# The gates' chunks of a two-layer decoder step in a folded form: one product of 512 columns for the rest and the rounded head

## The edit

The 32 gate chunks of each layer are summed by `folded` in place of `product`. Per k tile that is five matmuls (512, 264, 264, 264 and 256 columns) in place of six (three of 256, three of 264). The first 256 columns of the PSUM slot then hold the rest's sum for the first 256 tokens, apart from the sum for those tokens beside them. VectorE takes the chunk out in four steps: it copies the rest's sum out, scales the last 264 tokens, adds the two sums of the first 256, and scales those; the last step gives the signal `acc_out`.

```diff
-VEC_STEPS, ACT_STEPS, POOL_STEPS = 315, 157, 4
+VEC_STEPS, ACT_STEPS, POOL_STEPS = 411, 157, 4
...
+                        elif isinstance(kind, tuple):
+                            t = tiles[0] % 4
+                            for k in range(KD):
+                                w = slice(k * P, k * P + P)
+                                ins = folded(slot_of(n), whi[:, t, w], wlo[:, t, w], xs[:, k], k == 0, k == KD - 1)
                         else:
...
-                            out_of(n, gt[:, c % 4])
+                            head, tail, out = gt[:, c % 4, 0:TA], gt[:, c % 4, TA:T], acc_of(slot_of(n))
+                            dve.wait_ge(s["acc_done"], at("acc_done", layer) + n + 1)
+                            rest = st(nc.vector.tensor_copy(head, rest_of(slot_of(n))))
+                            tt(tail, out[:, TA:T], rstd[:, TA:T], ALU.mult)
+                            st.need(rest)
+                            st.need(tt(head, out[:, 0:TA], head, ALU.add))
+                            tt(head, head, rstd[:, 0:TA], ALU.mult, "acc_out")
```

## What the kernel has to compute

```python
def trunk_layer(x, ...):                       # two layers; T = 512 prompt + 8 decode tokens
    xn = rms_norm(x, norm_mix)
    proj = xn @ w_in                           # (T, 1024) @ (1024, 8976); the last 4096 columns are the gates
    ... four mixers give o_a, o_b, o_c, o_d, 512 channels each
    branch_d = jnp.einsum('blrc,rcd->blrd', branches, w_branch)
    g = jax.nn.sigmoid(gates.reshape(B, L, N_BRANCH, D_MODEL))
    merged = jnp.einsum('blrd,blrd->bld', g, branch_d)
    x = x + merged @ w_out
    ... SwiGLU channel mixer
```

## Baseline

| | busy us | share of the span | instructions |
|---|---|---|---|
| TensorE, matmuls | 1970.1 | 99% | 15320 |
| TensorE, weight loads | 1882.8 | 94% | 15320 |
| VectorE | 1315.9 | 66% | 2165 |
| ScalarE | 793.0 | 40% | 1235 |
| GpSimd | 154.2 | 8% | 116 |

### Profiler output for the unedited kernel

How to read it: one execution, slowest core, us unless ns; L and a number is a source line. 1 busy time by engine, 2 the same in 40 slices (tenths; PEclk the granted TensorE clock), 3 DMA queues, 4 the chain that set the end, 5 groups by cost and what they waited for, 6 DMA issues and landing times.

```text
span 1996.8 us, 36949 instructions
## 1 busy us (share of the span) xinstructions
PE 1970.1 (99%) x15320; PEld 1882.8 (94%) x15320; DVE 1315.9 (66%) x2165; ACT 793.0 (40%) x1235; POOL 154.2 (8%) x116
## 2 busy tenths in 40 slices
PE   7999999999999999999999999999999999999998
PEld 7999999999999999999999999999999999999998
DVE  5978689745557664466658777886464666644667
ACT  5533423645433432233235244246454333322332
POOL 0000000211112000000300000002120110000003
PEclk9999999999999999999999999999999999999999
DMA  6332123223322222222432312231223222223223
GB/s 254 97 108 85 64 96 107 88 75 106 128 85 94 97 79 95 100 85 82 146 126 96 109 65 85 96 107 67 94 97 139 85 85 104 75 95 106 84 83 129
DMA packets 38288, 199.45 MB, mean 100 GB/s; under 512 B 9298, under 2 KB 10450, under 8 KB 19664
## 3 DMA queue, kind: packets, MB, share of 16 engines
q1 hardware_dynamic: 29376, 180.03, 25.6%
q10 hardware_dynamic: 8784, 17.57, 2.5%
HBM read 187.42 MB, written 12.29 MB: 100 GB/s over the span
## 4 chain that ended last, share of the span: by engine, by line
PE 94%; DVE 4%; ACT 2%; issue 1%; DMA 0%; DVEq 0%
PE acc L632 46%; PE acc L652 14%; PE acc L655 7%; PE acc L654 7%; PE acc L658 7%; PE acc L647 7%; PE m L750 1%; ACT tmp L1039 1%; PE m L737 1%; PE m L673 1%; PE m L693 0%; PE acc L931 0%; PE m L836 0%; PE m L824 0%; PE m L758 0%
## 5 line engine op out<-in xcount | busy, mean ns | idle before, releaser
L632 PE MATMUL acc<-xs,whi 128*128 128x256 f32 (+1 forms) x4480 | 722.9, 284 | 0.0
L632 PEld LDWEIGHTS acc<-xs,whi 128*128 128x128 f32 x4480 | 618.1, 189 | 0.0
L632 PE MATMUL acc<-xs,wlo 128*128 128x256 f32 x2240 | 459.9, 287 | 12.7 <-DVE xs L1377 10.0
L1060 ACT ACTIVATE whi<-raw 128x1024 fp32r<-128x1024 f32 (+2 forms) x340 | 329.8, 998 | 233.3 <-PE acc L658 105.5
L1396 DVE TENSOR_TENSOR wlo<-raw,whi 128x1024 fp32r<-128x1024 f32 (+2 forms) x340 | 402.4, 1192 | 22.6 <-ACT whi L1060 22.3
L632 PEld LDWEIGHTS acc<-xs,wlo 128*128 128x128 f32 x2240 | 349.8, 189 | 24.6 <-DVE wlo L1361 10.0
L652 PE MATMUL acc<-xs,whi 128*128 128x512 f32 x704 | 277.1, 394 | 0.0
L1039 ACT ACTIVATE gt<-gt 128x520 f32<-128x520 f32 x226 | 144.3, 638 | 189.1 <-DVE gt L1387 184.2
L655 PE MATMUL acc<-xs,whi 128*128 128x264 f32 x704 | 200.2, 284 | 0.0
L654 PE MATMUL acc<-xs,whi 128*128 128x264 f32 x704 | 200.1, 284 | 0.0
L658 PE MATMUL acc<-xs,wlo 128*128 128x264 f32 x704 | 199.4, 283 | 0.0
(11 more groups left out here) (249 smaller groups left out, 2963.1 us busy)
## 6 DMA issues: line engine op xcount, KB each, us to landing
raw<-in_wt SPq DMA_DIRECT2D x142, 1024.0 KB, 4.7
raw<-in_wt SPq DMA_DIRECT2D x16, 768.0 KB, 4.1
raw<-in_wt SPq DMA_DIRECT2D x16, 640.0 KB, 3.9
x<-yt ACTq DMA_DIRECT2D x2, 2080.0 KB, 9.2
yt<-x ACTq DMA_DIRECT2D x16, 260.0 KB, 2.1
x<-in_xt SPq DMA_DIRECT2D x4, 520.0 KB, 6.9
yt<-in_xt SPq DMA_DIRECT2D x1, 2080.0 KB, 17.2
s<-in_gs ACTq DMA_DIRECT2D x4, 512.0 KB, 3.6
```

Of the source, the lines that this page charges most:

```text
L632: ins = nc.tensor.matmul(out[:, part], a, of_part, start=first and n == 0, stop=last and n == 2)
L1060: nc.scalar.activation(whi[:, ts, 0:length], raw[:, e, off:off + length], ACT.Copy)\
```

## Measured

The edit hardly moved the run time (+0.32%).

The changed kernel takes 2004.27 us (median of 9 runs, 2003.5 to 2006.42) against 1997.93 us for the kernel before on the same chip: 6.3 us more, a ratio of 1.0032 with a 95% interval of 1.0022 to 1.0042. It is slower, and not "no real difference".

A forecast was written before the change was run, and what follows sets the result against it. The prediction took TensorE, busy for 99% of the span and paced by columns, as the bound; 1997.75 - 2.1 for dropped matmuls + 2.0 where VectorE is late + 2.0 at the first gates gave about 2000 us, range 1995.5 to 2007.

The forecast's parts named there:

- no real difference: Whole kernel: forecast of about 2000 us against 1997.75, a time within 0.2% of the kernel before; chance 0.54.
- the dropped matmul: TensorE, gate chunks: one matmul of six fewer saves some 4 ns for each of 512 k tiles, about 2.1 us.
- VectorE's chain of four: Gate chunk removal: four operations in a row, about 1.7 us against 0.69, so the buffer comes free some 1.0 us later.
- where VectorE is already late: Gate chunk taken out at 364.33 us behind a full queue: the extra 1.0 us falls on the path per layer, 2.0 us.
- The third chunk, the one that was priced: Gate chunk taken out at 364.33 us: its longer removal adds 1.0 us to TensorE's wait in each of two layers.
- the sum: Whole kernel: 1997.75 - 2.1 (matmuls) + 2.0 (late VectorE) + 2.0 (first gates), about 2000 us.
- the stretch of the first gates: First gates, where attention keeps VectorE about 75% busy: estimated another 1 us per layer, 2.0 us in all.
- its unfavourable case of 2006 us: Both crowded stretches: VectorE delays weight splits and sigmoids; TensorE waits 1.0 us at some five gate chunks per layer.

## Looking back

### Why the prediction was right in its mechanism and low in its size

The main cause of the measured 6.3 us: a gate's chunk is now taken out of PSUM by four VectorE steps of 0.42 us in a row, 1.54 us in all, where one step took 0.69, and in a few places of each layer TensorE waits on the end of that chain, directly for the buffer or through ScalarE's work behind it. (Branches are counted from zero below.) With the four steps alone, over the matmuls of before, the kernel took 2004.98 us against 1998.13. With the folded matmuls alone it took 1996.95. With four gate chunks of each layer put back and the other 28 left folded, it took 1997.51; with only those four folded, 2002.77.

**That columns set TensorE's pace and the dropped matmul is worth next to nothing: right in kind, too large in size.** The prediction took 717 ns for a k tile of the old form and 713 of the folded one, 4 ns for each of 512 k tiles, 2.1 us. In an undisturbed run of chunks this holds, as the timeline of TensorE shows with two successive starts of gate chunks, before

```profile
517.14 0.40 PE L632 MATMUL acc<-xs,wlo 128*128 128x256 f32 x2
...
522.88 0.40 PE L632 MATMUL acc<-xs,wlo 128*128 128x256 f32 x2
```

and after the change.

```profile
519.87 0.39 PE L652 MATMUL acc<-xs,whi 128*128 128x512 f32 x1
...
525.57 0.39 PE L652 MATMUL acc<-xs,whi 128*128 128x512 f32 x1
```

The step falls from 5.74 to 5.70 us, as much as 8 k tiles of 4 ns. But most gate chunks don't stand in such a run: TensorE's small products for the mixers lie between them. Over half of the 60 steps without a new stall shrank by less than 0.01 us or not at all. Over the 60 gate chunks without a new stall the traces give back 0.6 us, 0.8 over all 64 with the folded matmuls alone. The timing of that run (ratio 0.9995, 0.9986 to 1.0004) can't tell 0.8 from 2.1. The Trainium skill, "TensorE: Matmul & The Clock Gate", section "Wait — 56ns, not 53.3ns?", gives a fixed cost of about 2.5 ns for every matmul. By it one matmul less per k tile would give an estimate of 1.3 us; the traces show 0.6 to 0.8.

**That the price is VectorE's chain of four, about 1.0 us longer than one step: right, 0.15 us too long.** It measured 0.85 us longer (1.54 - 0.69). The Trainium skill, "Perfetto Trace Analysis", section "Optimizing Scalar/DVE Operations", says that every VectorE operation pays an access overhead of its own, larger on PSUM. The trace agrees as to the overhead: a step of 520 columns takes 0.69 us, and one of half as many 0.42. It doesn't show the difference of memories: the last step, which reads no PSUM, takes 0.42 like the three that do.

**That it shows where VectorE is already late, at the gates of branch 2, once per layer: right place, counted once too few.** The prediction let only the third gate chunk's chain fall on the path, 1.0 us per layer. It was the chains of the first and second that did, 0.8 us each, because VectorE and ScalarE form one chain through that whole stretch. The first delay passes on through the mixers' side work on both engines to the second chunk's removal, which began 1.01 us later than before (358.19 against 357.18 us). The third chunk, the one that was priced, cost under 0.1 us: its removal began 1.03 us later, hardly more than the second's, so TensorE had already been delayed by as much. Per layer 1.65 us, 3.3 in all, where 2.0 stood in the sum.

**That the stretch of the first gates costs another 1 us per layer: wrong.** VectorE is 79% busy there after the change (67.68 of the 86 us from 178 to 264 us), yet the steps from the gate chunks of branch 0 are 0.04 us shorter in the sum over both layers; the one that grew, grew by 0.05 and 0.06 us. Each chain there ended 2.7 us or more before the start that needs its buffer. At the gates of branch 2, where the longer chain cost 1.65 us per layer, VectorE is 82% busy (22.05 of the 27 us from 340 to 367 us), and around the norm, told of next, 64% (14.70 of the 23 us from 480 to 503 us). So a busy share doesn't tell a late engine.

**What the sum had no line for** was the norm of branch 3 at the end of branch 1's gates. The longer removal delays the gate's sigmoid on ScalarE, the sigmoid delays ScalarE's next square, and the norm's product on TensorE waits for that: its idling went from 0.80 to 1.81 us in the first layer, and this road costs some 2.1 us in both layers together. The prediction named this way, a delay passed on to the sigmoids, but only as a part of its unfavourable case of 2006 us.

So the sum was -2.1 + 2.0 + 2.0, and the traces say -0.6 for the matmuls, +5.4 for the stalls at branch 2 and at the norm, and +0.2 elsewhere, 5.0 us together. The 2.0 us for the first gates, which cost nothing, and the 2.1 us at the norm, which stood nowhere in the sum, made up for each other by luck. What is left is the gain, 1.5 us too large, and the stall at branch 2, 1.3 us too small, both in the same direction; so 2000 us became 2004.27, within the range of 1995.5 to 2007 but outside "no real difference". Open: the medians differ by 1.4 us more than the two profiled executions. The clock, told of below, is a candidate; it isn't shown for these runs.

### What to carry to other kernels

Before work is moved from the engine that sets the end to one that "has time", go along the timeline for places where the second engine's result is used at once: a start that follows the end of another engine's step without slack, or a bracket that names it. Follow the delay past the first consumer, too: the buffer's release and the sigmoid were two roads to TensorE, and with eight of the 64 chunks put back the cost was gone. Here a matmul stream that is paced by its columns gained little from fewer, wider matmuls (0.6 to 0.8 us from 512 fewer), and the gain of an undisturbed run of chunks wasn't the gain between interruptions.

### What the runs showed of the hardware that was not expected

A longer wait of TensorE can be followed by a stretch at the lower of its two clock levels (1.2 and 2.4 GHz), which costs more than the wait has grown by. These are windows of the second layer (length, then busy time of TensorE, weight loads, VectorE, ScalarE, GpSimd, then granted clock, DMA share, GB/s). Before:

```profile
1125.00:1133.00 8.00, 7.69 (x67) 7.46 (x65) 7.19 (x14) 1.59 (x2) 0.00 (x0) 1.00 0.40 133
1133.00:1141.00 8.00, 8.00 (x57) 7.88 (x57) 4.81 (x11) 2.69 (x10) 0.00 (x0) 0.79 0.19 54
...
1480.00:1490.00 10.00, 9.20 (x70) 8.76 (x69) 6.92 (x10) 7.45 (x12) 1.31 (x1) 1.00 0.30 107
1490.00:1498.00 8.00, 8.00 (x68) 7.98 (x67) 8.00 (x9) 3.60 (x4) 4.79 (x3) 1.00 0.30 83
```

After:

```profile
1134.00:1142.00 8.00, 8.00 (x71) 7.86 (x71) 6.37 (x13) 2.38 (x10) 0.00 (x0) 1.00 0.08 11
...
1483.00:1490.00 7.00, 5.18 (x36) 4.79 (x36) 4.86 (x9) 5.13 (x9) 0.00 (x0) 0.98 0.27 94
1490.00:1496.00 6.00, 6.00 (x37) 5.71 (x37) 4.81 (x8) 4.30 (x6) 1.48 (x2) 0.74 0.17 70
```

With the four steps alone:

```profile
1134.00:1142.00 8.00, 8.00 (x58) 7.86 (x59) 6.10 (x13) 2.65 (x10) 0.00 (x0) 0.79 0.08 10
...
1491.00:1497.00 6.00, 6.00 (x34) 5.64 (x35) 4.66 (x8) 4.32 (x7) 1.30 (x1) 0.72 0.26 107
```

Before, the clock fell once in this layer, behind the attention's small products, and the chunk there took 1.55 us longer than the same chunk of the kernel after, where it didn't fall. Of the six traces of this case, that of the kernel after is the only one without this fall. After the change it fell instead behind the longer wait for the norm, where TensorE had been busy for 5.18 of 7.00 us, and the steps there grew by 1.6 us beyond the wait's 1.0. In the first layer the same wait, 1.81 us, was followed by no fall, so it isn't shown what decides. With the four steps alone it fell in both places, and that profiled execution took 2005.23 us. Between the two traces of before and after, the clock's part comes to nothing, by luck. The Trainium skill, "TensorE: Matmul & The Clock Gate", section "What's actually happening", says that a gate sets the share of the clock by how busy TensorE has recently been, and the rows show it only in part: TensorE was busy for 5.18 of 7.00 us ahead of one fall, but for 7.69 of 8.00 ahead of another, and 9.20 of 10.00 were followed by none. The times of the runs with the four steps alone go with the granted clock of the whole span: three took 2003.1 to 2003.3 us at 0.999, and four took 2005.0 to 2007.6 us at 0.996 or 0.997. Where the clock fell in them was not seen, but for the one that was profiled.
